# Two norms issued later, four row tiles turned by transposing transfers, and the last row tile's end in halves, in an encoder layer on eight cores

## Chip, cores and metric

The kernel runs on the 8 cores of one Trainium2 chip. Each core works alone on its share, with no exchange between cores. The metric is the time of one execution on the device, in microseconds, as the slowest core has it. The time before is 832.62 us, the median of 3 runs (832.38 to 833.99).

## What is computed

One layer of a bidirectional encoder for 4 sequences of 4096 tokens with 1024 channels, in float32 at the borders:

```python
h = rmsnorm(x, mix_norm_g)
q, k, v, g_attn, cb, cc, ch, g_conv = split(h @ w_in)          # 8 x 512 columns
p_j = softmax(q_j @ k_j.T / 8 - slope_h * |t - s|)             # j = 1, 2; 4 heads
o_attn = rmsnorm((p_1 - lam * p_2) @ v, subln_g) * (1 - lambda_init) * silu(g_attn)
o_conv = cb * depthwise_conv3(cc * ch, conv_w) * silu(g_conv)
x1 = x + concat(o_attn, o_conv) @ w_out
x2 = x1 + sigmoid(rmsnorm(x1, ple_norm_g) @ w_ple_gate) * (p @ w_ple_proj)
y = rmsnorm(x2, final_norm_g)
```

A core has one half of one sequence: it writes the result for its own 2048 tokens, and needs keys and values of all 4096.

## The kernel before

**Tiles.** The tokens are cut into row tiles of 128: tiles 0 to 15 are the core's own, 16 to 31 the other half's. A row tile is loaded by SyncE (`load_x`), squared and summed by ScalarE (`sq`, line 1516), given its factor by GpSimd (`eps` and `rstd`, lines 1642 and 1647) and scaled into a bfloat16 tile `XN` by VectorE (`xn`, line 1177). There are two `XN` buffers, used in turn. Then the tile is turned, so that channels lie on the partitions. This is done in two ways:

- own tiles (0 to 15) by TensorE: eight 128x128 transposes into PSUM (`x_p`, line 938), which VectorE copies into `HT` (`ht`, line 1183). `HT` is 128 x 8 x 2048, so a tile's 128 columns recur eight times, one token row of `HT` apart.
- the other half's tiles (16 to 31) by a transposing transfer that SyncE issues (`x_t`, line 1775), into a slot of `HTO`, where a tile is contiguous in each partition.

**Stages.** First come the projections of the own tokens: values by row tile (`v`), keys and queries by head and block of four row tiles (`kq`), each eight matmuls of 128x512 (line 909). ScalarE copies a key or query group out (`kq_out`, line 1536), GpSimd squares it (`kq_sq`, line 1672), and when the four heads of a block are squared, TensorE sums the squares over the channels (`norm`, line 987) and VectorE takes the maximum (`norm_max`, line 1235). When all own blocks are summed, a bound for the softmax follows (`own_kq` to `own_bias`). Attention over own keys starts there; the other half's tiles are normed, turned and projected between its first attention tiles. Then come the convolutions, the output projection, and last, row tile by row tile, the gate and the final norm: `pg`, `tanh_pg` (line 1593), `pp`, `gated` (line 1479), `x2` (line 1485), `sq4` (line 1581), `eps4`, `rstd4` (lines 1740 and 1747), `out` (line 1491) and `store` (line 1802). The final row tiles, 10 to 15, go through this at the very end.

**Order.** The order of all steps is written out ahead, in Python: `plan_projections` by hand, `plan_attention` with a small planner (`Plan`). Every engine walks through the same list of steps and issues those that are its own, so the list gives the order on each engine, and the waits are semaphores between steps. `later(delay, step)` in `Plan` puts a step some rounds behind; `due` issues what has come due, and drops nothing. In the stage of the own projections the list has, near its end: `kq` of key blocks 2 and 3 with `tokens(16)` to `tokens(19)` between the heads of key block 3, then query block 3, `v` 12 and 13, the last `norm` (of query block 3), the bound, with `v` 14, the first head of key block 4 and `v` 15 between its steps, and the first scores. `tokens(n)` issues, for tile n, `xn`, `x_t`, the load of tile n + 4, and `sq`, `eps` and `rstd` of tile n + 2 where that is 20 or 21. So the squares of tiles 20 and 21 stand ahead of the copies of query block 3 on ScalarE. They wait for loads of x that SyncE can issue only when `xn` of tiles 16 and 17 is done, since the buffers of four row tiles are used again:

```python
            if row_load(k) > 1:
                sp.wait_ge(*done("xn", max(e for e in range(k) if row_slot(e) == row_slot(k))))
```

The weight block of the queries (`load_w`, key `"q"`, lands in ZONE, line 1607) is issued by GpSimd during the key projections; the first `kq` of the queries waits for it. In the code `ld.turned(k)` is the landing of a transposing transfer, `ld.out(t)` that of a store.

## Time and profile before

| what | us |
|---|---|
| median of 3 runs | 832.62 (832.38 to 833.99) |
| the profiled execution | 833.07 |
| its span on the slowest core (core 7) | 832.0 |
| spans of the eight cores | 828.4 to 832.0 |
| TensorE busy on core 7 | 764.8 (92% of the span) |
| ScalarE, VectorE, GpSimd busy | 548.1, 412.1, 241.3 |

The span is the time from the first to the last instruction or transfer of a core; the execution's own time is 1.07 us longer than the longest span. Matmuls of one group follow each other faster than one lasts: eight of 128x512 last 1.89 us in the timeline, and the next group starts 1.73 us after them. PE is TensorE, PEld its weight loads, DVE VectorE, ACT ScalarE, POOL GpSimd and SP SyncE. Names in the rows are those of the memory: `XN`, the row tiles of x, the weights of the queries, the scores' exponentials and more lie in ZONE, the turned tiles of the other half and the squares in MIXC.

### The profile page before, as it was taken

The numbers are of one execution on the slowest core, as the hardware profiler recorded it, in microseconds if no ns is written. First come the engines' busy times: TensorE is split into PE (matmuls) and PEld (weight loads), VectorE is DVE, ScalarE is ACT, GpSimd is POOL, SyncE is SP. The second block draws the span as 40 slices with busy tenths as digits, with TensorE's granted clock in tenths as the row PEclk, the third lists the DMA queues.
The fourth block names the chain that finished last, engine by engine and source line by source line (L and its number), as shares of the span: only waits on it lengthen the run. The fifth ranks groups of instructions, "written<-read, shape, count | busy, mean of one in ns | idle before, by whom it ended". The sixth has DMA issues, their size and how long they took to land.

```text
span 832.0 us, 18321 instructions; the slowest of 8 cores (828.4 to 832.0 us)
## 1 busy us (share of the span) xinstructions
PE 764.8 (92%) x6360; PEld 420.6 (51%) x6360; DVE 412.1 (50%) x674; ACT 548.1 (66%) x686; POOL 241.3 (29%) x341
## 2 busy tenths in 40 slices
PE   2999989999899899999999999999999899999995
PEld 1544434565555455555555555554555555555442
DVE  3663444223335744455558757525343434344587
ACT  3464428786566667767555557887878778887443
POOL 2476633320100412330044451304220404040122
PEclk8899999999999999999999999999999999999998
DMA  8970245441350020032000234532122023240143
GB/s 197 279 174 16 53 113 122 111 86 27 70 84 2 1 52 2 2 102 52 1 2 1 52 54 75 100 69 47 43 101 64 14 64 89 78 128 18 36 77 151
DMA packets 46839, 58.46 MB, mean 70 GB/s; under 512 B 35616, under 2 KB 35744, under 8 KB 45472
## 3 DMA queue, kind: packets, MB, share of 16 engines
q1 hardware_dynamic: 43872, 43.14, 18.4%
q0 software_dynamic: 2880, 14.16, 10.6%
q8 instruction: 55, 0.90, 0.4%
q14 instruction: 32, 0.26, 0.1%
HBM read 54.67 MB, written 8.39 MB: 76 GB/s over the span
## 4 chain that ended last, share of the span: by engine, by line
PE 72%; DVE 8%; ACT 7%; issue 7%; DMA 4%; POOL 1%; SPq 1%; DVEq 0%; ACTq 0%; POOLq 0%
PE psA L1063 16%; PE psR L1091 13%; PE psS L1031 10%; PE psR L909 9%; PE psS L909 7%; ACT ZONE L1567 5%; PE psR L914 5%; PE psR L1132 4%; DMA ZONE<-x 3%; DVE ZONE L1312 2%; PE psR L1143 1%; PE psS L1132 1%; PE psS L1027 1%; PE psA L938 1%; DVE ZONE L1177 1%
## 5 line engine op out<-in xcount | busy, mean ns | idle before, releaser
L1567 ACT ACTIVATE ZONE<-psS,bias 128x1024 bf16<-128x1024 f32 (+3 forms) x340 | 326.2, 1008 | 99.3 <-PE psS L1031 83.4
L1063 PE MATMUL psA<-VA,ZONE 128*128 128x129 bf16 x3034 | 219.0, 221 | 5.9 <-DVE ZONE L1312 3.1
L1063 PEld LDWEIGHTS psA<-VA,ZONE 128*128 128x128 bf16 x3034 | 191.4, 98 | 64.1 <-issue 19.7
L1031 PE MATMUL psS<-QT,KT 64*128 64x512 bf16 (+3 forms) x858 | 133.0, 359 | 13.7 <-ACT ZONE L1567 11.5
L1091 PE MATMUL psR<-HT,WB 128*128 128x512 bf16 x384 | 91.8, 380 | 2.2 <-DVE SGA L1387 1.3
L1567 ACT ACTIVATE ZONE<-psS,bias_own 128x1024 bf16<-128x1024 f32 (+3 forms) x69 | 65.3, 999 | 19.6 <-PE psS L1031 14.5
L1031 PEld LDWEIGHTS psS<-QT,KT 64*128 64x128 bf16 x858 | 34.3, 93 | 58.2 <-issue 35.6
L1678 POOL TENSOR_SCALAR c<-rs,neglam 128x4 f32<-128x4 f32 x15 | 6.6, 443 | 194.2 <-DVE rs L1340 194.2
L1091 PEld LDWEIGHTS psR<-HT,WB 128*128 128x128 bf16 x384 | 33.4, 97 | 52.4 <-issue 18.8
L1740 POOL TENSOR_SCALAR v<-ss 128x1 f32<-128x1 f32 x32 | 8.6, 268 | 170.5 <-ACT QT L1575 68.2
L1672 POOL TENSOR_TENSOR MIXC<-KT 128x512 bf16<-128x512 bf16 x32 | 34.2, 1071 | 62.9 <-ACT KT L1536 62.8
L1132 PE MATMUL psR<-HT 128*128 128x512 bf16 x168 | 43.8, 384 | 1.5 <-DVE HT L1479 1.0
L1479 DVE SCALAR_TENSOR_TENSOR HT<-HT,psR 128x512 f32<-128x512 f32 x20 | 13.8, 688 | 60.4 <-PE psR L1143 60.4
L1548 ACT ACTIVATE ZONE<-ZONE 128x512 f32<-128x512 f32 x32 | 20.2, 630 | 31.8 <-DVE ZONE L1286 31.8
L1516 ACT ACTIVATE ZONE<-ZONE 128x1024 bf16<-128x1024 f32 x24 | 25.3, 1053 | 19.5 <-DMA ZONE<-x 19.3
L1177 DVE SCALAR_TENSOR_TENSOR ZONE<-ZONE,rstd_all 128x1024 bf16<-128x1024 f32 x24 | 34.4, 1440 | 6.7 <-POOL rstd_all L1647 4.4
L909 PE MATMUL psR<-HT,WB 128*128 128x512 bf16 x152 | 36.4, 383 | 0.0
L1286 DVE COPY ZONE<-psR 128x512 f32<-128x512 f32 x32 | 22.1, 690 | 21.8 <-PE psR L909 13.3
L1091 PE MATMUL psR<-HT,MIXC 128*128 128x512 bf16 x128 | 30.4, 380 | 0.0
L909 PE MATMUL psR<-MIXC,WB 128*128 128x512 bf16 (+1 forms) x152 | 28.5, 334 | 1.9 <-DMA MIXC<-ZONE 1.4
L1452 DVE TENSOR_TENSOR KT<-psR,KT 128x512 f32<-128x512 f32 x12 | 8.3, 692 | 41.9 <-PE psR L914 41.9
L1642 POOL TENSOR_SCALAR v_all<-ss_all 128x1 f32<-128x1 f32 x32 | 15.1, 471 | 45.4 <-ACT ZONE L1516 44.2
(228 smaller groups left out, 1100.6 us busy)
## 6 DMA issues: line engine op xcount, KB each, us to landing
ZONE<-x SPq DMA_DIRECT2D x24, 512.0 KB, 5.5
y<-HT SPq DMA_DIRECT2D x13, 512.0 KB, 2.7
WB<-w_in POOLq DMA_DIRECT2D x6, 1024.0 KB, 10.1
SGA<-x SPq DMA_DIRECT2D x8, 512.0 KB, 14.1
KT<-x SPq DMA_DIRECT2D x8, 512.0 KB, 4.4
VA<-x SPq DMA_DIRECT2D x8, 512.0 KB, 5.1
HT<-w_g POOLq DMA_DIRECT2D x1, 2048.0 KB, 19.2
y<-ZONE SPq DMA_DIRECT2D x3, 512.0 KB, 2.6
```

The source lines that it names most:

```text
L909: ins = pe.matmul(bank, lhsT=lhs(c), rhs=rhs(c), start=(c == 0), stop=(c == 7))
L914: return pe.matmul(bank, lhsT=lhs, rhs=m.WOUT[c][:, half * 512:(half + 1) * 512], start=start, stop=stop)
L1031: ins = pe.matmul(m.psS[b][:, j * 512 + s0 * 128:j * 512 + s1 * 128], lhsT=m.KT[64 * j:64 * j + 64, h, kt * 128:(kt + 1) * 128], rhs=m.QT[ ...
L1063: ins = pe.matmul(m.psA[bk][:, col * 129:col * 129 + 129], lhsT=m.ET[e][:, j * 512 + sb * 128:j * 512 + (sb + 1) * 128], rhs=m.VA[:, t["h" ...
L1091: ins = pe.matmul(bank, lhsT=m.WB[buf][:, c, c0:c0 + 128], rhs=m.HT[:, c, j * 512:(j + 1) * 512], start=(c == 0), stop=(c == 7))
L1132: ins = pe.matmul(bank, lhsT=m.X1NT[turn_slot(t)][:, c, :], rhs=m.WG[:, c, cols], start=(c == 0), stop=(c == 7))
L1177: dve.scalar_tensor_tensor(out=m.XN[k % 2], in0=m.XT[row_slot(k)], scalar=m.rstd_all[:, k:k + 1], in1=m.GMIX, op0=ALU.mult, op1=ALU.mult). ...
L1286: dve.tensor_copy(out=m.GRAW[p.raw[kind, key]], in_=m.bank[p.bank[turn, key]]).then_inc(sem[kind], 1)
L1516: act.activation(out=m.JUNK, in_=m.XT[row_slot(k)], func=AF.Square, scale=1.0 / 32.0, accum_out=m.ss_all[:, k:k + 1]).then_inc(sem["sq"], 1)
L1548: act.activation(out=m.GTH, in_=m.GRAW[p.raw[raw, key]], func=AF.Tanh, scale=0.5).then_inc(sem[kind], 1)
L1567: act.activation(out=dst.rearrange("p (j q) -> p j q", j=2)[:, :, s0:s1], in_=scores, func=AF.Exp, bias=bias, scale=1.0).then_inc(sem["exp ...
L1672: pool.tensor_tensor(out=m.SQB[square_slot(block, h, j)], in0=dst, in1=dst, op=ALU.mult).then_inc(sem["kq_sq"], 1)
```

## The change

It has three parts.

1. The squares, `eps` and `rstd` of row tiles 20 and 21 are issued after the last `norm` of the own blocks, ahead of the bound (`own_kq`), instead of within `tokens(18)` and `tokens(19)`.
2. Own row tiles 12 to 15 are turned by transposing transfers into `HT` instead of by TensorE and VectorE (`NPE = 12`). Four times eight transposes and four copies go; four transfers on SyncE's queue come, at the places in the order where `x_p` and `ht` stood. `xn` of tiles 14 to 17 waits for the landing of the tile two before it. `v` 12 to 15 and the keys and queries of block 3 wait for landings.
3. For row tile 15, `x2`, the square, `out` and the store are done in two halves of 512 columns. The first half's `x2` stands behind the first `gated`, ahead of the second; the two sums of squares are added in `eps4`. The delays are shorter (1 and 2 instead of 3 and 5 rounds).

```diff
@@ -22,6 +22,7 @@
 
+NPE = 12
 NXT = 8
@@ -112,7 +113,7 @@
 
-LENGTH = {"xn": 1.3, "merge": 1.3, "recip": 0.2, "o_ss": 0.7, "conv_0": 0.5, "conv_1": 0.8, "conv_2": 0.8, "mix_c": 0.7, "x1n": 1.3,
+LENGTH = {"x2_half": 0.7, "out_half": 0.7, "xn": 1.3, "merge": 1.3, "recip": 0.2, "o_ss": 0.7, "conv_0": 0.5, "conv_1": 0.8, "conv_2": 0.8, "mix_c": 0.7, "x1n": 1.3,
           "x2": 1.3, "out": 1.3, "halo_cols": 0.1, "bias": 0.3, "evac": 0.5, "va": 0.65, "c_raw": 0.65, "u": 0.65,
@@ -229,8 +230,11 @@
     def turned(k):
-        p.add("x_p", k)
-        p.add("ht", k)
+        if k < NPE:
+            p.add("x_p", k)
+            p.add("ht", k)
+        else:
+            p.add("x_t", k)
         if k + 8 < 20:
@@ -250,7 +254,7 @@
         for step in token_tile(p, n):
-            if step[0] not in ("sq", "eps", "rstd") or step[1] >= 20:
+            if step[0] not in ("sq", "eps", "rstd"):
                 p.add(*step)
@@ -316,6 +320,8 @@
         tick()
+    for k in (20, 21):
+        squared(k)
     for kind in ("own_kq", "own_sum", "own_sel"):
@@ -444,7 +450,13 @@
         p.add("gated", (t, half))
-        if half:
+        if t == 15:
+            p.later(0, ("x2_half", (t, half)))
+            p.later(1, ("sq4_half", (t, half)))
+            if half:
+                p.later(1, ("eps4", t), ("rstd4", t))
+                p.later(2, *[step for n in range(2) for step in (("out_half", (t, n)), ("store_half", (t, n)))])
+        elif half:
             p.later(0, ("x2", t))
@@ -646,7 +658,7 @@
 TRANSFERS = {"load_x", "load_w", "load_gmix", "load_consts", "load_wout", "load_pt", "load_wg", "load_gains", "load_x2", "x_t", "x1_t",
-             "store", "half", "warm"}
+             "store", "store_half", "half", "warm"}
 
@@ -763,7 +775,7 @@
         self.r3 = sb("r3", [128, 16], F32)
-        self.ss4 = sb("ss4", [128, 16], F32)
+        self.ss4 = sb("ss4", [128, 17], F32)
         self.v4 = sb("v4", [128, 16], F32)
@@ -855,7 +867,7 @@
     def turned(self, k):
-        return self.xt[k % 2], 16 * ((k - 16) // 2 + 1)
+        return self.xt[k % 2], 16 * ((k - NPE) // 2 + 1)
 
@@ -864,7 +876,7 @@
     def out(self, t):
-        return self.stored[row_home(t)], 16 * (t // NGP + 1 if t < 13 else 1)
+        return self.stored[row_home(t)], 16 * (t // NGP + 1 if t < 13 else 2 if t == 15 else 1)
 
@@ -949,7 +961,7 @@
                 pe.wait_ge(*ld.weights("v"))
-            if k < 16:
+            if k < NPE:
                 pe.wait_ge(*done("ht", k))
@@ -961,7 +973,7 @@
                 pe.wait_ge(*ld.weights(block))
-            if h == 0 and j < 4:
+            if h == 0 and 4 * j < NPE:
                 pe.wait_ge(*done("ht", 4 * j + 3))
@@ -1057,7 +1069,7 @@
                         elif bk < 2:
-                            pe.wait_ge(*done("ht", 14 + bk))
+                            pe.wait_ge(*done("ht", NPE - 2 + bk))
                         else:
@@ -1170,7 +1182,7 @@
                 dve.wait_ge(*done("gmix", 0))
-            if k >= 18:
+            if k >= NPE + 2:
                 dve.wait_ge(*ld.turned(k - 2))
@@ -1485,6 +1497,20 @@
 
+        elif kind == "x2_half":
+            t, half = key
+            cols = slice(half * 512, (half + 1) * 512)
+            dve.wait_ge(*done("gated", key))
+            dve.scalar_tensor_tensor(out=m.GP[row_home(t)][:, cols], in0=m.GP[row_home(t)][:, cols], scalar=0.5,
+                                     in1=m.X[out_slot(t)][:, cols], op0=ALU.mult, op1=ALU.add).then_inc(sem["x2_half"], 1)
+
+        elif kind == "out_half":
+            t, half = key
+            cols = slice(half * 512, (half + 1) * 512)
+            dve.wait_ge(*done("rstd4", t))
+            dve.scalar_tensor_tensor(out=m.GP[row_home(t)][:, cols], in0=m.GP[row_home(t)][:, cols], scalar=m.r4[:, t:t + 1],
+                                     in1=m.GFIN[:, cols], op0=ALU.mult, op1=ALU.mult).then_inc(sem["out_half"], 1)
+
         elif kind == "out":
@@ -1575,6 +1601,13 @@
 
+        elif kind == "sq4_half":
+            t, half = key
+            act.wait_ge(*done("x2_half", key))
+            act.activation(out=m.X[out_slot(t)].bitcast(BF16)[:, half * 1024:half * 1024 + 512],
+                           in_=m.GP[row_home(t)][:, half * 512:(half + 1) * 512], func=AF.Square, scale=1.0 / 32.0,
+                           accum_out=m.ss4[:, t + half:t + half + 1]).then_inc(sem["sq4_half"], 1)
+
         elif kind in ("sq4", "sq4_last"):
@@ -1736,7 +1769,14 @@
             ss, v = (m.ss3, m.v3) if n == "3" else (m.ss4, m.v4)
-            pool.wait_ge(*done("sq" + n + ("" if t < 12 else "_last"), t))
+            if kind == "eps4" and t == 15:
+                pool.wait_ge(*done("sq4_half", (t, 1)))
+            else:
+                pool.wait_ge(*done("sq" + n + ("" if t < 12 else "_last"), t))
+            if kind == "eps4" and t == 15:
+                pool.tensor_scalar(out=v[:, t:t + 1], in0=ss[:, t:t + 1], scalar1=ss[:, t + 1:t + 2], scalar2=EPS, op0=ALU.add,
+                                   op1=ALU.add).then_inc(sem[kind], 1)
+                continue
             pool.tensor_scalar(out=v[:, t:t + 1], in0=ss[:, t:t + 1], scalar1=1.0, scalar2=EPS, op0=ALU.mult,
@@ -1772,7 +1812,8 @@
                 sp.wait_ge(*done("v", k - 6))
-            sp.dma_start_transpose(out=m.HTO[:, other_slot(k), :, :], in_=m.XN[k % 2]).then_inc(ld.xt[k % 2], 16)
+            sp.dma_start_transpose(out=m.HT[:, :, k * 128:(k + 1) * 128] if k < 16 else m.HTO[:, other_slot(k), :, :],
+                                   in_=m.XN[k % 2]).then_inc(ld.xt[k % 2], 16)
 
@@ -1795,6 +1836,12 @@
             sp.dma_start_transpose(out=m.X1NT[turn_slot(t)], in_=m.X1N[turn_slot(t)]).then_inc(ld.x1t[turn_slot(t)], 16)
+
+        elif kind == "store_half":
+            t, half = key
+            cols = slice(half * 512, (half + 1) * 512)
+            sp.wait_ge(*done("out_half", key))
+            sp.dma_start(out=m.y_d[t * 128:(t + 1) * 128, cols], in_=m.GP[row_home(t)][:, cols]).then_inc(ld.stored[row_home(t)], 16)
 
```

## Rows read from the trace of the kernel before

**Rows 1.** The page's head and its chain that ended last, by engine

```profile
span 832.0 us, 18321 instructions; the slowest of 8 cores (828.4 to 832.0 us)
...
PE 72%; DVE 8%; ACT 7%; issue 7%; DMA 4%; POOL 1%; SPq 1%; DVEq 0%; ACTq 0%; POOLq 0%
```

**Rows 2.** Spans and clock of two cores

```profile
core 1: 830.9 us, clock 0.988
...
core 7: 832.0 us, clock 0.987
```

**Rows 3.** The chain in order of time, 94 to 115 us: start, length, what

```profile
94.48 3.45 PE psS L909 x16
...
102.29 5.51 DMA ZONE<-x
...
111.10 3.05 POOL MIXC L1672 x3
```

**Rows 4.** Timeline of core 7, 106 to 120 us: start, length; in brackets, idle before

```profile
106.12 1.76 SPq L1775 DMA_TRANSPOSE MIXC<-ZONE  x1
...
107.94 1.06 ACT L1516 ACTIVATE ZONE<-ZONE 128x1024 bf16<-128x1024 f32 x1 [5.42 <-DMA ZONE<-x]
...
110.74 1.89 PE L909 MATMUL psR<-WB,HT 128*128 128x512 bf16 x8
...
114.39 0.40 PE L987 MATMUL psA<-MIXC,ones_b 128*32 128x512 bf16 x4 [1.76 <-POOL MIXC L1672]
...
116.46 1.89 PE L909 MATMUL psS<-MIXC,WB 128*128 128x512 bf16 x8
...
118.72 0.60 ACT L1536 ACTIVATE KT<-psS 128x512 bf16<-128x512 f32 x1 [7.68 <-PE psS L909]
```

**Rows 5.** Timeline of core 1, TensorE, the same stretch

```profile
111.82 1.89 PE L909 MATMUL psR<-WB,HT 128*128 128x512 bf16 x8
115.06 0.40 PE L987 MATMUL psA<-MIXC,ones_b 128*32 128x512 bf16 x4 [1.35 <-POOL MIXC L1672]
```

**Rows 6.** Timeline of core 7, TensorE: tile 12 is turned

```profile
68.78 0.61 PE L938 MATMUL psA<-ident_b,ZONE 128*128 128x128 bf16 x8
...
69.22 3.62 PE L909 MATMUL psS<-HT,ZONE 128*128 128x512 bf16 x16
```

**Rows 7.** Timeline of core 7, 56 to 65 us: `xn` 12, and queries' first group

```profile
56.79 2.10 DVE L1177 SCALAR_TENSOR_TENSOR ZONE<-SGA,rstd_all,ZONE 128x1024 bf16<-128x1024 f32 x1
...
63.60 1.89 PE L909 MATMUL psR<-HT,ZONE 128*128 128x512 bf16 x8 [0.18 <-DMA ZONE<-w_in]
```

**Rows 8.** The transposing transfers of line 1775, as a group

```profile
L1775 SPq DMA_TRANSPOSE MIXC<-ZONE x16: 1215/1220/1764, 93.6 to 196.1; - x16
...
DMA to landing us min/median/max: 3.0/3.7/6.1
```

**Rows 9.** Stretches: length, busy per engine, PE clock, DMA share, GB/s

```profile
60.00:63.00 3.00, 3.00 (x15) 1.37 (x14) 2.89 (x11) 2.91 (x8) 0.20 (x2) 1.00 0.84 212
800.00:802.00 2.00, 2.00 (x11) 0.89 (x10) 1.85 (x2) 1.34 (x3) 0.87 (x4) 1.00 0.68 135
829.00:832.00 3.00, 0.00 (x0) 0.00 (x0) 0.24 (x1) 0.00 (x0) 0.00 (x0) 0.50 0.43 175
```

**Rows 10.** Timeline of core 7, 821 to 832 us: the last row tile

```profile
822.95 0.68 DVE L1479 SCALAR_TENSOR_TENSOR ZONE<-ZONE,psA 128x512 f32<-128x512 f32 x1
...
823.55 0.68 DVE L1479 SCALAR_TENSOR_TENSOR ZONE<-ZONE,psS 128x512 f32<-128x512 f32 x1
...
824.34 1.23 DVE L1485 SCALAR_TENSOR_TENSOR ZONE<-ZONE,VA 128x1024 f32<-128x1024 f32 x1
...
825.65 1.06 ACT L1581 ACTIVATE VA<-ZONE 128x1024 bf16<-128x1024 f32 x1 [2.29 <-DVE ZONE L1485]
826.62 0.19 ACT L1581 ACTIVATION_READ_ACCUMULATOR VA<-ZONE 128x1 f32 x1
...
827.96 1.28 DVE L1491 SCALAR_TENSOR_TENSOR ZONE<-ZONE,r,WB 128x1024 f32<-128x1024 f32 x1 [1.20 <-POOL r L1747]
```

## The prediction

> **What bounds the kernel now.** I read the head and the chain that ended last first: TensorE carries 72% of it [rows 1], so a part of this change counts where TensorE stands still or does work that can go, and at the very end, where the chain leaves TensorE. Then the cores: core 7 sets the time, core 1 is 1.1 us behind it [rows 2]. The profiled execution took 833.07 us and its span is 832.0; the median of the runs is 0.45 below the execution. I work in the profile's times and take the sum off the median.
>
> The chain in order of time shows one detour before the attention [rows 3]: a load of x (5.51 us), then ScalarE's copies of query block 3, then three of GpSimd's squares in a row (to 114.15), then the sum of query block 3. The timeline shows why [rows 4]. ScalarE stood idle for 5.42 us ahead of the square of tile 21, which waits for that load, with the four query copies queued behind it. TensorE went on, since other groups were ready, until the sum of query block 3, which wants all four squares: it started at 114.39, with value tile 13 from 110.74 ahead of it.
>
> **Part 1, the squares of tiles 20 and 21 later.** Sixteen matmuls of 128x512 last 3.62 us and eight last 1.89 [rows 4, 6], so a group of eight holds TensorE for 3.62 - 1.89 = 1.73, and I count from start to start. Value tile 13 started at 110.74, so the sum could have started at 112.47. It lost 114.39 - 112.47 = **1.92 us** [rows 4]. On core 1 it lost 115.06 - 111.82 - 1.73 = 1.51 [rows 5]. With the two squares gone from in front, the copy of the last query head follows its matmuls: those end 0.16 after value tile 12 starts (110.74 - 1.73 = 109.01), at 109.2; a copy of 128x512 takes 0.60 [rows 4], a square on GpSimd 3.05 / 3 = 1.02 [rows 3], with some 0.3 between engines: 111.2, which is 1.3 before 112.47. So all 1.92 goes. The moved work: two squares of 1.06 and 0.19 on ScalarE, two `eps` and two `rstd` on GpSimd. They land in ScalarE's idle 7.68 us before 118.72 [rows 4], and tile 20's factor is wanted only by its `xn` after the first scores. The loads of x are not moved on SyncE's queue. If the cover is gone they cost 2.5 us. What is late next: the first head of key block 4 (116.46) waits for the turned tile 19, whose transfer is issued at 106.12 and lands 3.0 to 6.1 later, so by 112.2 [rows 4, 8]. TensorE comes 1.92 sooner, at 114.5; that leaves 2.3.
>
> **Part 2, tiles 12 to 15 by transfers.** TensorE: eight transposes take from 68.78 to 69.22, 0.44 us [rows 6], four times, all on TensorE's unbroken path: **1.77 us**. VectorE loses four copies off the critical path: nothing. The four transfers take SyncE 1.2 us each to issue [rows 8]; nothing but the transfers of tile 16 and later stands behind them there, and those wait for `xn` 16 anyway. `xn` 14 now waits for the landing of tile 12: that is issued when `xn` 12 ends, at 58.9 [rows 7], and lands by 65.0 at the worst of 6.1 [rows 8]. Behind it on VectorE is the maximum of query block 0, which TensorE reaches only six groups, 10.4 us, after the first query group. The last one, tile 15, can go when `xn` 15 is done, at about 77 as far as VectorE's order lets it, and is wanted by key block 3 at 94.48 [rows 3]. All this is covered, at nothing.
>
> What is not covered is the load of the query weights. It is the one large transfer in flight at 58.9, and the first query group waits for it: 0.18 us of visible wait before 63.60 on core 7 [rows 7]. In 60 to 63 us the DMA engines were busy for 0.84 of the time [rows 9]. The transfer of tile 12 falls in that stretch. Its own work on the engines, from a transposing transfer of the same size that ran almost alone, is 2 x 0.68 = 1.36 us [rows 9]. Idle room is 3 x 0.16 = 0.48, so the weights land 1.36 - 0.48 = **0.88 us later**, and TensorE waits that much longer. Bounds: 0, if the weights' own queue and not the engines sets their pace; 1.8, if the engines work on it as long as the slowest of the 16 took to issue, 1.76 [rows 8], and the idle room is no help. Below 0 it can't be, since no transfer goes away. I take 0.88, which is worked out from the busy share itself. The later three meet no load: in the order of the steps no load is issued between that of tile 19, ahead of `xn` 12, and that of tile 20.
>
> Here a rule of the Trainium skill speaks against the change. First the row: it says that a 256 KB transfer works for 1.36 us [rows 9], which is 190 GB/s, with a contiguous target. The Trainium skill, page VectorE: DVE Perf Modes, section The three transpose paths, puts a 128x128 turn at 390 ns on TensorE and 1309 ns by transfer, and advises TensorE. By its figures a tile of eight would take 3.1 us on TensorE and 10.5 by transfer, an estimate from that page; the trace has 0.44, and 3.0 to 6.1 to landing, so neither size holds here.
>
> **Part 3, the last tile.** VectorE ran the two `gated` from 822.95 and 823.55, then `x2` from 824.34 to 825.57 [rows 10]. An instruction that waits for the one before starts 0.79 after it (823.55 to 824.34), one that doesn't 0.60. Now: `gated` 822.95, half `x2` 823.74, `gated` 824.34, half `x2` 825.13, ending about 825.8 with 0.68 for a half: 0.2 late. The square then covers 512 columns: 0.60 for 1.06, so 1.16 from start to sum read becomes 0.70, 0.46 sooner. First half of `out` starts 0.26 before 827.96, at 827.7; the second 0.60 later, ends at 829.0 against 829.24: 0.26 gained. Behind it is the store: the DMA engines work 3 x 0.43 = 1.29 us on it after 829 [rows 9]; half of it runs before, so 0.64 less, if a half row costs half. Sum **0.90 us**. Bounds: 0.26 if short rows cost as much as long ones, 1.3 if the half `x2` is free. `out` of tile 14, behind the second half `x2`, is pushed by 0.2 and ends about 827.0, ahead of the 827.7 at which the last tile's factor comes.
>
> **Sum.** 1.92 + 1.77 + 0.90 - 0.88 = 3.71 us: 832.62 - 3.7 = **828.9**. Core 1 would go by 3.3 from 1.1 lower and stays below core 7. The loads after 120 us are issued behind steps of TensorE or VectorE and move with them, so nothing should absorb the shift.
>
> **Rivals.**
> - The weights are not held up: their pace was set elsewhere. For it: engines were idle for 0.16 of the stretch; core 7 waited just 0.18. Against: 0.84 is near full. Sum 4.6, time 828.0.
> - The new target is strided, and that makes the transfer dearer: the upper bound, 1.8 for 0.88, time 829.8. For it: no row shows a transfer into `HT`, all have contiguous targets. The Trainium skill, DMA: Bandwidth & Descriptors, section Latency and other measured facts, says that a transpose with a non-contiguous middle dimension reaches 261 GB/s where a contiguous one reaches 350 to 400; the trace's 190 is below both.
> - The wait of part 1 comes back at key block 4: the landing of tile 19 slips by over 2.3 us. Against: the slowest landing of 16 is already in the 112.2. All 1.92 given back: 830.8.
> - Slower than before: the transfer of tile 12 does not share the engines with the weights but stops them from issue to landing, and then its work comes on top: up to 6.1 + 1.36 = 7.5 at the first query group at 63.60. It decides from 4.6 on. For it: loads of x beside transposing transfers took 5.51 us [rows 3]. Against: the engines moved both kinds at once there. 832.6 + 7.5 - 4.6 = 835.5.
> - Slower in another way: turned tiles come late. With a landing of L each in a row from 58.9, tile 15 lands at 58.9 + 4L, wanted at about 93.6: at L above 8.7 TensorE waits, from L = 9.6 on the gain is gone. L is 3.0 to 6.1 [rows 8], so no. Three times the median landing of 3.7, 11.1, would give 103.3 - 93.6 = 9.7 lost and 838.6. The 10.5 that the Trainium skill's page on VectorE leads to would give 836.2.
> - The change does not do what it says: some other wait holds all gains (a wait of ScalarE before the first scores, say): 832.6. Nothing in the rows is for it.
>
> **How the numbers follow.** Forecast 828.9: 0.50. Weights not held up, 828.0: 0.15. Strided, 829.8: 0.07. Wait back at key block 4, 830.8: 0.14. No effect: 0.05. Weights stopped: 0.06. Turned tiles late: 0.03. The range runs from 827.4, all bounds at their best (0 for the weights, 1.3 for the end, 0.3 of scatter), to 831.0, which takes in the wait that comes back; 0.14 is left above, and a little for scatter. A measurement of this kernel can tell 0.2%, 1.67 us. Faster by more: 0.50 + 0.15 + 0.07 and more than half of 0.14, 0.80. Within: 0.12. Slower: 0.08.
>
> **What would show it.** In the profile after: no wait of ScalarE for x before the query copies, and the last sum of the own blocks 1.73 after value tile 13; no transposes after tile 11; the first query group at about 64.5 on core 7; four more transposing transfers, each landing within 6.1; the first head of key block 4 at 113.7 instead of 116.46; the store's engine work behind the last `out` half 0.65 us instead of 1.29. I am wrong if the first query group starts beyond 65.5, if TensorE waits for a turned tile of 12 to 19, or if the stretch from first scores to last matmul grows.

## The result and the profile after

| | before | after |
|---|---|---|
| median of 7 runs each, same chip, us | 833.16 (831.85 to 834.05) | 829.29 (828.01 to 832.05) |
| ratio after / before, 95% interval | | 0.9958 [0.9942, 0.9974] |
| span of the slowest core, us | 832.0 (core 7) | 829.6 (core 0) |
| mean span of the eight cores, us | 829.75 | 826.11 |

The ratios here and below are of executions in the fast state; in the slow one the cores of a die run at a lower clock (0.81 on the slowest core of one execution of e11, 939 us) and are left out.

The gain is 0.42%, about 3.5 us (forecast 3.7: 828.9, and 829.29 was measured). The slowest core is another one now: core 7 went from 832.0 [rows 2] to 824.3, core 0 only from 829.7 to 829.6. Of core 7's 7.7 us, 3.6 lie between the first query group and the bound and 0.4 at the end, where the change acts; 0.95 lie ahead of it and 2.75 in the attention. The cores of the profiled execution after, and the span line of its page with the chain by engine:

```profile
core 0: 829.6 us, clock 0.984
...
core 7: 824.3 us, clock 0.985
```

```profile
span 829.6 us, 18163 instructions; the slowest of 8 cores (824.3 to 829.6 us)
...
PE 73%; DVE 8%; issue 8%; ACT 6%; DMA 3%; POOL 1%; SPq 1%; DVEq 0%; ACTq 0%; POOLq 0%
```

TensorE carries about the same share of the chain as before (73% and 72% [rows 1]). So I compare stage by stage, on core 7 where the prediction stood, and as means of the eight cores.

**The wait for x ahead of the query copies is gone.** The timeline of core 7 after, at the place of [rows 4]:

```profile
62.65 1.89 PE L921 MATMUL psR<-HT,ZONE 128*128 128x512 bf16 x8
...
106.53 0.60 ACT L1562 ACTIVATE QT<-psS 128x512 bf16<-128x512 f32 x1 [1.13 <-PE psS L921]
107.03 1.05 ACT L1542 ACTIVATE ZONE<-ZONE 128x1024 bf16<-128x1024 f32 x1
107.27 1.04 POOL L1705 TENSOR_TENSOR MIXC<-QT 128x512 bf16<-128x512 bf16 x1 [0.69 <-ACT QT L1562]
108.00 1.89 PE L921 MATMUL psR<-WB,HT 128*128 128x512 bf16 x8
108.26 1.06 ACT L1542 ACTIVATE ZONE<-ZONE 128x1024 bf16<-128x1024 f32 x1
...
109.82 0.40 PE L999 MATMUL psA<-MIXC,ones_b 128*32 128x512 bf16 x4
...
111.89 1.89 PE L921 MATMUL psS<-MIXC,WB 128*128 128x512 bf16 x8
```

The last query copy comes first and waits only for its matmuls; the squares of tiles 20 and 21 follow it (107.03 and 108.26). The sum (L999) starts 109.82 - 108.00 = 1.82 after value tile 13, against 114.39 - 110.74 = 3.65 before [rows 4]: 1.83 less. (1.82 is the normal distance on every core, 0.09 more than my 1.73.) The first head of key block 4 starts at 111.89, 2.07 behind the sum as before: no new wait.

**The first query group of core 7 starts at 62.65, not at 64.5.** It was at 63.60 before [rows 7]. Where TensorE does wait for the weights, it is for less than before in this execution: at most 0.55 us (core 6), against 1.08 (core 1); in e9, the same kernel again, it is up to 1.43. TensorE's timeline on core 0:

```profile
63.92 1.89 PE L921 MATMUL psR<-HT,ZONE 128*128 128x512 bf16 x8 [0.20 <-DMA ZONE<-w_in]
```

**The turned tiles** on core 0, by the source line of the transposing transfers:

```profile
L1815 SPq DMA_TRANSPOSE MIXC<-ZONE x16: 1232/1238/2177, 92.2 to 194.0; - x16
L1815 SPq DMA_TRANSPOSE HT<-ZONE x4: 1232/1233/2442, 59.3 to 77.1; - x4
...
  DVE ZONE L1189: 3.0, 3
  PE psR L921: 1.4, 1
...
DMA to landing us min/median/max: 3.0/3.3/6.6
```

The strided target costs the same issue time and lands like the others [rows 8], 6.6 at the most. That is over the 6.1 that I named as a sign: tile 12's transfer took 4.9 to 6.6 on the eight cores, and the slowest transfer of all 7.1 (core 1). VectorE waits three times in `xn` for them, 3.0 us together, and TensorE once, 1.4 us at 197 us, for a tile of the other half. This wait of TensorE stood before the change too, with 1.4 us on every core, and so did most of VectorE's. New is what `xn` 14 waits for tile 12: 0.29 here, at most 0.63 on any core, off the path. TensorE waits for none of tiles 12 to 19.

**The last tile**, timeline of core 0 (before: [rows 10]):

```profile
820.98 0.68 DVE L1491 SCALAR_TENSOR_TENSOR ZONE<-ZONE,psA 128x512 f32<-128x512 f32 x1
821.77 0.69 DVE L1504 SCALAR_TENSOR_TENSOR ZONE<-ZONE,VA 128x512 f32<-128x512 f32 x1
822.38 0.68 DVE L1491 SCALAR_TENSOR_TENSOR ZONE<-ZONE,psS 128x512 f32<-128x512 f32 x1
823.16 0.69 DVE L1504 SCALAR_TENSOR_TENSOR ZONE<-ZONE,VA 128x512 f32<-128x512 f32 x1
823.95 0.63 ACT L1607 ACTIVATE VA<-ZONE 128x512 bf16<-128x512 f32 x1 [0.67 <-DVE ZONE L1504]
824.49 0.18 ACT L1607 ACTIVATION_READ_ACCUMULATOR VA<-ZONE 128x1 f32 x1
824.85 0.38 POOL L1777 TENSOR_SCALAR v<-ss 128x1 f32<-128x1 f32 x1 [1.99 <-ACT VA L1607]
825.38 0.56 POOL L1787 TENSOR_TENSOR r<-v,mhalf 128x1 f32<-128x1 f32 x1
826.05 1.42 DVE L1511 SCALAR_TENSOR_TENSOR ZONE<-ZONE,r,WB 128x512 f32<-128x512 f32 x2 [1.00 <-POOL r L1787]
826.87 0.99 SPq L1844 DMA_DIRECT2D y<-ZONE  x2
```

Step by step, core 0 after against core 7 before [rows 10]: start of the first `gated` to the end of `x2` 2.87 against 2.62, +0.25; to the end of the accumulator's read 0.82 against 1.24, -0.42; from there to the start of `out` 1.38 against 1.15, +0.23; `out` 1.42 against 1.28, +0.14; end of `out` to the end of the span (829.6) 2.13 against 2.76, -0.63. Sum -0.43. The +0.23 is a term that I had not: `eps4` of the last tile now adds two halves of the sum of squares, with a second scalar read from memory, and takes 0.38 instead of 0.19 on every core.

The store in short windows (columns: length, busy time of PE, PEld, DVE, ACT and POOL, then PE clock, DMA share and GB/s); first core 0 after, where `out` ends at 827.47, then core 7 before, where it ends at 829.24:

```profile
827.25:827.50 0.25, 0.00 (x0) 0.00 (x0) 0.21 (x1) 0.00 (x0) 0.00 (x0) 0.50 0.02 0
827.50:827.75 0.25, 0.00 (x0) 0.00 (x0) 0.00 (x0) 0.00 (x0) 0.00 (x0) 0.50 0.14 57
827.75:828.00 0.25, 0.00 (x0) 0.00 (x0) 0.00 (x0) 0.00 (x0) 0.00 (x0) 0.50 0.95 377
```

```profile
829.75:830.00 0.25, 0.00 (x0) 0.00 (x0) 0.00 (x0) 0.00 (x0) 0.00 (x0) 0.50 0.00 0
830.00:830.25 0.25, 0.00 (x0) 0.00 (x0) 0.00 (x0) 0.00 (x0) 0.00 (x0) 0.50 0.47 197
```

From there to its end the engine work sums to 1.36 us after and to 1.28 before. So all of it is behind `out` in both, and not half of it, 0.65: my sign failed, though the 0.64 that hung on it came (0.63). The first half's store is issued at 826.87; its work starts some 0.2 us behind the end of `out`, where before it started some 0.9 behind, and the second half's follows it without a gap. What is saved is the issue latency ahead of the work, not half of the work.

**All cores, stage by stage.** The table has means of the eight cores of each profiled execution, read off their timelines; the part number says which parts of the change a kernel has. "Lost" is the start of the last `norm` of the own blocks less the start of value tile 13; "gap" runs from the first query group to the matmul of the bound (`own_all`), "attention" from there to the last `exp` (L1593 after), "end" from the last `pp` matmul to the end of the span.

| kernel | first query group | lost | gap | attention | end | mean span |
|---|---|---|---|---|---|---|
| before | 63.55 | 2.92 | 53.87 | 659.24 | 10.39 | 829.75 |
| after | 63.43 | 1.82 | 50.98 | 658.91 | 10.07 | 826.11 |
| e1 (part 1) | 64.33 | 1.82 | 52.76 | 659.85 | 10.40 | 830.05 |
| e2 (part 2) | 63.97 | 2.71 | 51.86 | 658.76 | 10.36 | 827.66 |
| e3 (part 3) | 64.14 | 3.00 | 54.16 | 659.62 | 10.30 | 830.94 |
| e5 (all, 2 spare transfers) | 64.36 | 1.82 | 50.95 | 658.59 | 10.10 | 826.71 |
| e6 (all, tile 12 held) | 64.85 | 1.82 | 50.96 | 661.20 | 10.05 | 829.80 |
| e7 (parts 1, 2) | 64.58 | 1.82 | 50.96 | 661.09 | 10.45 | 829.77 |
| e8 (all, `x2` whole) | 63.88 | 1.82 | 50.97 | 658.12 | 9.89 | 825.56 |
| e9 (as after) | 64.01 | 1.82 | 50.98 | 659.24 | 10.10 | 827.02 |
| e10 (e8, early weights) | 63.87 | 1.82 | 50.98 | 658.39 | 10.01 | 825.96 |

The mean span fell by 3.64: 0.12 ahead of the first query group, 2.89 in the gap, 0.33 in the attention, 0.32 at the end. The 2.89 is the change and repeats within 0.03 in every kernel of the table with parts 1 and 2. The 0.33 is chance: one kernel run again (e9) moves there by as much, and ahead of the first query group by 0.58.

### The profile page after: what moved, and what is told of

Read it like the earlier page. It is cut to its first block, busy times and chain, and to the rows that moved or that the text cites. A ratio compares the mean times of both kernels' runs of the same rounds, so it can differ in the third digit from the quotient of the medians.

```text
span 829.6 us, 18163 instructions; the slowest of 8 cores (824.3 to 829.6 us)
## 1 busy us (share of the span) xinstructions
PE 750.7 (90%) x6231; PEld 419.9 (51%) x6328; DVE 408.5 (49%) x672; ACT 549.0 (66%) x688; POOL 244.3 (29%) x341
## 4 chain that ended last, share of the span: by engine, by line
PE 73%; DVE 8%; issue 8%; ACT 6%; DMA 3%; POOL 1%; SPq 1%; DVEq 0%; ACTq 0%; POOLq 0%
PE psA L1075 17%; PE psR L1103 12%; PE psS L1043 10%; PE psR L921 10%; PE psS L921 8%; PE psR L926 4%; ACT ZONE L1593 4%; PE psR L1144 4%; DMA ZONE<-x 3%; DVE ZONE L1324 2%; PE psS L1144 1%; PE psR L1155 1%; PE psS L1039 1%; PE psA L950 1%; ACT HT L1626 1%
## 5 line engine op out<-in xcount | busy, mean ns | idle before, releaser
L1593 ACT ACTIVATE ZONE<-psS,bias 128x1024 bf16<-128x1024 f32 (+3 forms) x340 | 326.2, 1008 | 98.0 <-PE psS L1043 82.0
L1103 PE MATMUL psR<-HT,WB 128*128 128x512 bf16 x358 | 87.0, 380 | 5.7 <-issue 2.5
L1593 ACT ACTIVATE ZONE<-psS,bias_own 128x1024 bf16<-128x1024 f32 (+3 forms) x69 | 65.4, 999 | 20.3 <-PE psS L1043 15.2
L1144 PE MATMUL psR<-HT 128*128 128x512 bf16 x158 | 41.6, 380 | 2.7 <-DVE HT L1491 1.2
L921 PE MATMUL psR<-HT,WB 128*128 128x512 bf16 x144 | 35.5, 387 | 1.3 <-issue 1.2
L1103 PE MATMUL psR<-HT,MIXC 128*128 128x512 bf16 x118 | 28.3, 380 | 1.5 <-issue 1.4
L1324 DVE SCALAR_TENSOR_TENSOR ZONE<-psA,fAB,ZONE 128x129 f32<-128x129 f32 x88 | 23.9, 344 | 7.0 <-PE psA L1075 6.6
```

The source lines that it names most:

```text
L921: ins = pe.matmul(bank, lhsT=lhs(c), rhs=rhs(c), start=(c == 0), stop=(c == 7))
L1103: ins = pe.matmul(bank, lhsT=m.WB[buf][:, c, c0:c0 + 128], rhs=m.HT[:, c, j * 512:(j + 1) * 512], start=(c == 0), stop=(c == 7))
L1144: ins = pe.matmul(bank, lhsT=m.X1NT[turn_slot(t)][:, c, :], rhs=m.WG[:, c, cols], start=(c == 0), stop=(c == 7))
L1324: ins = dve.scalar_tensor_tensor(out=total[:, r, :], in0=src[:, r - r0, :], scalar=m.fAB[:, h, f0 + r:f0 + r + 1], in1=total[:, r, :], op0 ...
L1593: act.activation(out=dst.rearrange("p (j q) -> p j q", j=2)[:, :, s0:s1], in_=scores, func=AF.Exp, bias=bias, scale=1.0).then_inc(sem["exp ...
```

## Experiments

### Each part alone

e1, e2 and e7 switch the branch for tile 15 off (part 3); e1 and e3 set `NPE` to 16 (part 2); e2 and e3 put the squares of tiles 20 and 21 back (part 1):

```diff
-        if t == 15:
+        if False:
...
-            if step[0] not in ("sq", "eps", "rstd"):
+            if step[0] not in ("sq", "eps", "rstd") or step[1] >= 20:
...
-    for k in (20, 21):
-        squared(k)
...
-NPE = 12
+NPE = 16
```

> Part 1 alone. Both theories: the sum of query block 3 follows value tile 13 by 1.73 to 1.82 us on every core; in the profile before it lost 0.62 to 1.92 us there (mean of the eight cores 1.19), so the matmul of own_all comes 1.2 earlier in the mean of the cores. Time 1.2 to 1.9 lower, 831.3 to 832.0 against 833.2. Rival (the wait comes back at key block 4): TensorE waits for tile 19 and own_all moves by under 0.5.

> Part 2 alone. Theory A (the weights' own queue sets their pace): the first query group starts at 63.4 to 63.6 in the mean of the cores as before, TensorE gains 4 x 0.44 = 1.77, but ScalarE still waits for x of tile 21, so part of it can go into the wait before the last sum; own_all 1.5 to 1.8 earlier. Theory B (shared engines, as predicted): first query group 0.88 later in the mean, own_all 0.9 earlier. Time: A 831.5, B 832.3.

> Part 3 alone. Last pp matmul to the end of the span 10.0 to 10.1 instead of 10.4 on every core (0.35, as in the changed kernel), not 9.5 (0.9, as predicted); eps4 of tile 15 0.38 us instead of 0.19. Nothing else moves: own_all as before. Time 832.8, not to be told from no change.

> Parts 1 and 2 without part 3. own_all as in the changed kernel, 114.4 in the mean; last pp to the end 10.4 instead of 10.07. Time 0.3 above the changed kernel: 829.6 if that is 829.3, ratio 0.996 to 0.997. If the prediction's 0.9 for part 3 were right it would be 830.2.

| kernel | ratio to before, 95% interval |
|---|---|
| e1: part 1 alone | 0.9981 [0.9963, 0.9998] |
| e2: part 2 alone | 0.9959 [0.9937, 0.9981] |
| e3: part 3 alone | 0.9993 [0.9971, 1.0015] |
| e7: parts 1 and 2 | 0.9963 [0.9946, 0.9980] |

The intervals of these ratios are 1.4 to 1.8 us wide to each side and can't tell e2 from e7; what a part gives is read from the stages.

Part 1 alone restores the 1.82 everywhere; its gap is 53.87 - 52.76 = 1.11 shorter. On core 7 of e1:

```profile
111.70 1.89 PE L921 MATMUL psR<-WB,HT 128*128 128x512 bf16 x8
113.53 0.40 PE L999 MATMUL psA<-MIXC,ones_b 128*32 128x512 bf16 x4
```

Part 2 alone shortens the gap by 2.01: 1.77 are the transposes, the rest is the loss ahead of the last `norm`, which is 2.71 instead of 2.92. ScalarE's wait for x stays, as ScalarE and then TensorE of core 7 of e2 show, with the four squares of GpSimd as the last releaser:

```profile
105.13 1.06 ACT L1540 ACTIVATE ZONE<-ZONE 128x1024 bf16<-128x1024 f32 x1 [4.35 <-DMA ZONE<-x]
...
108.99 1.89 PE L919 MATMUL psR<-WB,HT 128*128 128x512 bf16 x8
...
111.57 0.40 PE L997 MATMUL psA<-MIXC,ones_b 128*32 128x512 bf16 x4 [0.69 <-POOL MIXC L1703]
```

Part 3 alone leaves the gap (53.84 without core 6, which waited 1.87 us ahead of the last `norm` and then ran the groups behind it at half clock) and takes 0.09 off the end; its time can't be told from no change. Over all executions the end is 10.39, 10.40, 10.36 and 10.45 without part 3 and 10.04 to 10.30 in the seven with it as written (those of the table, e4 and e12) (mean 10.11): part 3 gives 0.29 us, not 0.90.

### Is it the weights that are held up?

My theory was that the transfer of tile 12 delays the query weights by 0.88; the rival that it doesn't. e5 issues two spare copies of the transfer behind it, and `xn` 14 waits for both copies too; e6 holds it until the weights have landed. Each has one execution (830.83 and 835.29 us).

```diff
             sp.dma_start_transpose(...)
+            if k == 12:
+                for extra in range(2):
+                    sp.dma_start_transpose(out=m.HTO[:, 3 + extra, :, :], in_=m.XN[0]).then_inc(ld.spare, 16)
...
                 dve.wait_ge(*ld.turned(k - 2))
+                if k == 14:
+                    dve.wait_ge(ld.spare, 32)
```

```diff
+            if k == 12:
+                sp.wait_ge(*ld.weights("q"))
```

> The changed kernel, with two more transposing transfers of tile 12 into free slots, right behind its own: three beside the load of the query weights instead of one, and xn 14 waits for all. Theory A (the weights' own queue sets their pace; transfers yield, not the weights): first query group at 63.4 to 64.0 in the mean of the cores, as in the changed kernel (63.43), while the landings of the transfers grow. Theory B (engines shared, as predicted): each adds 0.9 to 1.4, so 65.5 to 66.

> The changed kernel, with the transfer of tile 12 held on SyncE until the query weights have landed, so none is beside them. Theory A: first query group as in the changed kernel, 63.4 in the mean. Theory B: 0.9 earlier wherever a core waited for the weights. In both own_all follows 51 us after it, as in the changed kernel (114.41 - 63.43).

First query group, mean of cores: without a transfer beside the weights (before, e1, e3) 64.01 on average; with one (after, e2, e7, e8, e9) 63.97; with the copies (e5) 64.36; held back (e6) 64.85, the latest of all where my theory wanted it early. One kernel repeated (after, e9) differs by 0.58, so this alone is a weak measure.

The traces have a sharper one, the time from the issue of the weights' load to its landing, again as means of the cores: 12.15, 12.61 and 12.31 without a transfer beside it (before, e1, e3), 11.74, 11.65, 12.89, 11.97 and 12.20 with one (after, e2, e7, e8, e9), 12.31 in e5 and 12.85 in e6. That is 12.36 without and 12.09 with one; 0.88 more would have been 13.24, which none of the five reaches. So the price of one transfer is 0 within the scatter. e5 tests two, not three: on every core its second copy was issued only once the weights had landed (on core 7 at 66.0, with the landing at 65.5). VectorE of core 7 of e5 waits for that copy ahead of `xn` 14:

```profile
69.32 1.28 DVE L1192 SCALAR_TENSOR_TENSOR ZONE<-SGA,rstd_all,ZONE 128x1024 bf16<-128x1024 f32 x1 [3.25 <-DMA MIXC<-ZONE]
```

What is delayed is the transfer. Issues and median time to landing on core 0, 58 to 63 us, first of the kernel after, then of e10 (below), where the weights had landed at 58.0:

```profile
HT<-ZONE SPq DMA_TRANSPOSE x1, 6.2
```

```profile
HT<-ZONE SPq DMA_TRANSPOSE x1, 3.2
```

On the eight cores tile 12's transfer takes 4.9 to 6.6 beside the weights, and lands 1.8 to 2.4 behind them each time; in e10 it takes 3.1 to 3.6.

### What if four more tiles are turned by transfers?

e4 changes one number; their transfers then fall among the loads of x and of the weights. e12 adds to it an earlier load of the query weights (the diff of e10, below).

```diff
-NPE = 12
+NPE = 8
```

> All three parts, with own tiles 8 to 15 turned by transfers instead of 12 to 15. Theory A: another 4 x 0.44 = 1.77 us off TensorE if all landings are in time, own_all at 112.7 in the mean, time 827.5. Against it: the transfers of tiles 8 to 11 start at 43 to 55 us, beside loads of x and of the query weights, and value tile 11 wants tile 11 some 5 us after its xn. Theory B (shared engines): first query group later by 4 x 0.9 or so, and value tiles wait, so time 829 to 831.

> As e4 (tiles 8 to 15 by transfers), with the load of the query weights 4 us sooner. Theory A (in e4 the weights' load held up the transfers of tiles 10 and 11, whose landing took 8 to 12 us): the load is over sooner, TensorE waits less than the 5.9 us for tile 11, own_all near 117. Theory B (loads of x are what holds the transfers): no better than e4, own_all 121.

e4 is slower than before: 1.0054 [1.0035, 1.0073]. The timeline of TensorE on core 7, the landings of its transposing transfers, and its windows:

```profile
67.93 3.57 PE L921 MATMUL psS<-WB,HT 128*128 128x512 bf16 x8 [5.91 <-DMA HT<-ZONE]
```

```profile
DMA to landing us min/median/max: 3.0/3.7/11.9
```

```profile
64.00:66.00 2.00, 0.00 (x0) 0.00 (x0) 0.00 (x0) 1.46 (x4) 1.04 (x4) 1.00 1.48 104
66.00:68.00 2.00, 0.07 (x1) 0.10 (x2) 0.11 (x1) 0.00 (x0) 0.55 (x1) 0.53 0.72 220
68.00:70.00 2.00, 2.00 (x5) 0.62 (x6) 1.17 (x1) 0.00 (x0) 0.00 (x0) 0.50 0.83 229
```

TensorE stands still for 5.91 us for tile 11, whose transfer landed late, and the windows show what follows: the granted clock falls from 1.00 to 0.50 (2.4 to 1.2 GHz), and eight matmuls take 3.57 instead of 1.89 us. This is my second slow rival, "turned tiles come late", four tiles further on, where a landing takes up to 11.9 (the 8.7 from which I had it decide was reckoned for tile 15 and doesn't hold for tile 11). The delay runs the other way than my theory had it: loads hold up transposing transfers. The Trainium skill (VectorE: DVE Perf Modes, Rules for kernel authors) advises TensorE for a 128x128 turn where the target may be PSUM; with NPE = 12 the trace goes against it (1.78 us won), with NPE = 8 along with it, so here the place in the program decided.

With the weights loaded earlier (e12, one execution: 832.15) the matmul of the bound starts at 116.21 on average instead of 120.96, but landings still reach 12.9 us (core 7) and TensorE still waits, on core 0:

```profile
64.25 1.89 PE L921 MATMUL psS<-WB,HT 128*128 128x512 bf16 x8 [1.78 <-DMA HT<-ZONE]
```

The weights were thus what held up tile 11: its transfer took 8.2 to 11.9 us in e4 and 4.2 to 4.5 in e12, where tiles 9 and 10, now beside the weights, took 7.6 to 10.9. Tile 8's took 9.0 to 11.8 in e4 already, on core 7 with only loads of x in flight, so loads of x hold transfers up too.

### The last tile otherwise, and the weights earlier

In e8 `x2` and the square stay whole and only `out` and the store are halved, so `eps4` needs no second sum. e10 adds to it the load of the query weights ahead of its place. e9 is the kernel after, run again beside it.

```diff
-            p.later(0, ("x2_half", (t, half)))
-            p.later(1, ("sq4_half", (t, half)))
             if half:
+                p.later(0, ("x2", t))
-                p.later(1, ("eps4", t), ("rstd4", t))
+                p.later(1, ("sq4_last", t), ("eps4", t), ("rstd4", t))
```

```diff
+            if (j, h) == (0, 0):
+                p.add("load_w", "q")
...
-        if j == 0:
-            p.add("load_w", "q")
```

> The changed kernel, with x2 and the square of tile 15 whole again and only out and store in halves. Theory (the two half x2 cost 0.25 and the sum of two accumulators 0.23, about what the half square gives, 0.42; the gain of part 3 is the shorter last store alone): last pp to the end 10.0 as in the changed kernel or 0.05 less. Rival (halves of x2 and the square carry the gain): 10.3. Time as the changed kernel's.

> The changed kernel once more, to compare the next two with it on the same chip. Ratio 0.9958 as before, between 0.994 and 0.9975. First query group 63.4 to 64.4 in the mean of the cores, own_all 50.96 after it, last pp to the end 10.07.

> x2 and square of tile 15 whole, out and store in halves as in e8, and the load of the query weights issued some 4 us sooner, after the first head of key block 0. Theory A (these weights land a fixed 12 us after their issue, at their own pace): no core waits for them, first query group at 62.7 on all cores instead of 63.4 to 64.4, time 1.0 to 1.5 below the changed kernel. Theory B (the engines are full from 44 to 60 us, so what goes earlier pushes x, tile 12's transfer or the squares of x later): first query group at 63.5 or later, or TensorE waits for row tiles before it.

Timeline of core 0 of e8 (its `eps4` takes 0.19, and from the read of the sum to `out` 1.16):

```profile
817.19 0.19 ACT L1613 ACTIVATION_READ_ACCUMULATOR VA<-ZONE 128x1 f32 x1
817.54 0.19 POOL L1779 TENSOR_SCALAR v<-ss 128x1 f32<-128x1 f32 x1 [2.57 <-ACT VA L1613]
...
818.54 1.41 DVE L1510 SCALAR_TENSOR_TENSOR ZONE<-ZONE,r,WB 128x512 f32<-128x512 f32 x2 [1.20 <-POOL r L1786]
```

The end is 9.89 in e8, 10.01 in e10 and 10.13 in e11 (below), mean 10.01, against 10.11 as written. So the halves of `x2` and of the square gave nothing, and all of part 3's gain comes from the halves of `out` and of the store; whether e8's end is really shorter than the written one, 0.1 us can't say.

Ratios: e8 0.9964 [0.9948, 0.9980], e9 0.9961 [0.9940, 0.9982], e10 0.9935 [0.9911, 0.9958]. e10 is the fastest version measured, 829.39 us beside 834.5 of the kernel before, but its interval overlaps that of the change. Nor does its profile show a stage for it: no core waits for the weights any more, yet TensorE comes to the first query group at 63.87, no sooner than in e9 (64.01), and the matmul of the bound starts at 114.85, against 114.99. I don't call it an improvement.

### Why the cores differ: waits for x, and a pause of 3.10 us

Core 0 gained 3.0 us up to the matmul of the bound (117.9 to 114.9) and lost 3.3 in the attention (658.8 to 662.1). By the starts of its `exp` after and before, 2.2 us are lost up to 181 us and 2.8 around 290 us; 1.6 come back later, most of it behind 650 us, where core 0 before fell to half clock and after did not. For the first part, this is what ScalarE waited for (us in total, times, longest) on core 0, after in 117 to 181 us, before in 117 to 183:

```profile
ACT ZONE L1542 <- DMA ZONE<-x: 5.6, 3, 2.1
```

```profile
ACT ZONE L1516 <- DMA ZONE<-x: 3.4, 3, 2.2
```

It is the wait that part 1 took out at one place: a square of a row tile that has to wait for its load of x stands in ScalarE's order ahead of an `exp` that TensorE wants. It costs 2.2 us more here, and on core 3 of the same execution, whose attention is 658.3, it is 2.6 in all. Over all cores of all profiled executions but e11's, 104 of them, a linear fit of the attention to this wait up to 260 us and to the time at half clock takes up 96% of its variance, with about 1.05 us for each us of the wait and 0.3 for each us at half clock. This is an estimate from the traces; no run takes the wait away.

For the part around 290 us, the windows of core 0 after show a stretch at half clock behind the first `o_t`, and TensorE's timeline the pause ahead of it:

```profile
289.32 1.09 PE L1083 MATMUL psR<-ident_f,ZONE 128*128 128x128 f32 x4 [3.10 <-POOL ZONE L1751]
```

```profile
288.00:290.00 2.00, 0.68 (x4) 0.71 (x5) 1.29 (x1) 2.00 (x3) 1.61 (x2) 0.60 0.01 4
290.00:292.00 2.00, 2.00 (x18) 1.81 (x17) 0.75 (x1) 0.34 (x1) 0.00 (x0) 0.50 0.22 29
...
296.00:298.00 2.00, 2.00 (x24) 1.17 (x22) 0.93 (x2) 0.97 (x2) 0.00 (x0) 1.00 0.66 135
```

The same core of e10 has the same pause and keeps the full clock there:

```profile
288.62 0.63 PE L1082 MATMUL psR<-ident_f,ZONE 128*128 128x128 f32 x4 [3.10 <-POOL ZONE L1750]
```

```profile
288.00:290.00 2.00, 1.38 (x20) 1.38 (x20) 1.60 (x2) 1.63 (x2) 1.04 (x2) 1.00 0.03 4
```

The pause is there on every core of every kernel; around or behind it the granted clock is at 0.50 not at all, for some 3.4 us or for some 6.8 us. In the one execution each, cores with a fall were 7 of 8 before (not core 0), 8 after, 5 in e8 and 3 in e10. The fall does not tell the cores after apart: cores 2 to 5 have the 6.8 us as well, with an attention of 658.3 to 659.0. e11 was to fill the pause with twelve matmuls whose bank is overwritten afterwards, on top of e10:

```diff
+            if key == 3:
+                for _ in range(12):
+                    pe.matmul(bank, lhsT=m.ident_b[:], rhs=m.QT[:, 0, 0:512], start=True, stop=True)
```

> As e10, and 12 matmuls without use (128x512, 2.6 us) issued where TensorE stands idle for 3.10 us on every core at about 285 us, ahead of the fourth o_t. Theory C (this idle stretch is what lets the granted clock fall to half for some 7 us on most cores, which costs up to 3.5): no clock below 1.0 between 280 and 300 us on any core; own_all to the last exp 657 or less in the mean of the cores instead of 658 to 661; time 2 to 3 below e10. Rival (the clock falls for another reason, or the filler delays the transposes): clock dips there as before, no gain.

```profile
374.49 2.54 PE L1082 MATMUL psR<-QT,ident_b 128*128 128x512 bf16 x11 [0.16 <-issue]
```

I had the place wrong: key 3 is the fourth `o_t`, at 374 us, where TensorE does not pause (0.16 us idle ahead of the filler). So e11 only added work, 2.54 us of it: 0.9980 [0.9959, 1.0001], 0.0045 above e10, which is 3.8 us; what the other 1.2 are is open. It did not test whether filling the pause at 285 to 290 us keeps the clock. That stays open, as does what decides whether the clock falls.

## Where the prediction was right and where wrong

- **Part 1, 1.92: right on core 7** (1.83 at the sum), with its signs: no wait of ScalarE for x, the sum 0.09 behind the distance that I gave, no wait at key block 4 (a rival with 0.14). But the slowest core changes from one execution to the next, and the mean of the cores had only 2.92 - 1.82 = 1.10 to give. I read the loss on cores 1 and 7 and took it for what the kernel would gain.
- **Part 2, 1.77: right.** The gap gives 2.89 - 1.11 = 1.78 for it. No turned tile is late for TensorE, though tile 12's landing passed my 6.1 (up to 6.6, in e7 up to 7.8), and the strided target is not dearer (3.1 to 3.6 in e10): rival refuted.
- **Query weights held up by 0.88: wrong.** It is 0 within the scatter, the lower bound, and the rival "not held up" held. I added the transfer's work to a stretch in which the engines were busy for 0.84 of the time, and let the weights bear it. Their load takes 12.09 us with a transfer beside it and 12.36 without; the transfer bears it, with 4.9 to 6.6 instead of 3.1 to 3.6 (e10). Which rule among the DMA engines does this stays open.
- **Part 3, 0.90: mis-sized,** 0.29 came on the mean of the cores, 0.43 on the two timelines. On these the store gave its 0.63 of 0.64, by another way than I said, the square 0.42 of 0.46, and the half `x2` cost 0.25 for 0.2. Missing were the dearer `eps4` (+0.23) and the longer `out` in two halves (+0.14), which I had at the length of the whole.
- **Sum.** 3.71 forecast, about 3.5 by the runs, 3.64 by the mean spans. That they are so close is in part luck. The stages that the change touches give 1.10 + 1.78 + 0.29 = 3.17 on the mean core; against that I had 0.88 too little for the weights, 0.61 too much for part 3 and 0.82 too much for part 1. What is left up to 3.5 is scatter. I had named a longer attention as a sign of being wrong: it came on core 0 (+3.3), and in the mean of the cores the attention was 0.33 shorter.
- **The slow rivals.** "Weights stopped" is refuted. "Turned tiles late" is refuted at NPE = 12 and happens at NPE = 8, with tile 11 and not with tile 15.

## What to carry to other kernels

Where every core has its own wait, price a change on all of them: the slowest core's loss is not the gain, since another core is the slowest afterwards. A DMA share near full says that transfers meet, not which of them pays; here the short transposing transfer paid and the long load did not, so move work to transfers only where nothing large is in flight. Cutting the end of a kernel in halves is worth it at the store, whose issue latency can be hidden, and not at each small step ahead of it, where fixed costs eat it. A wait found at one place in an engine's order can stand at others: the squares that wait for x also hold up `exp` in the attention, and that told the cores apart more than the change did.

## What the hardware showed that I had not expected

- A transposing transfer of 256 KB lands in 3.0 us alone, in 4.9 to 6.6 beside the tail of a 1 MB weight load, and in up to 11.9 beside loads of x and weights (e4), while the weight load with one beside it took as long as without (12.09 against 12.36 us).
- GpSimd's `tensor_scalar` on 128x1 takes 0.19 us with constants as scalars and 0.38 with one read from memory (on all eight cores of e8 and of the kernel after).
- The same pause of TensorE of 3.10 us goes with full clock on one core and with 6.8 us at 1.2 GHz on another, in the same program and the same execution (e8: cores 0 and 5).
- A store issued in two halves starts its engine work some 0.2 us behind the last instruction instead of 0.9, with the work itself not shortened (1.36 against 1.28 us).
